# Three plain fp32 query chunks multiplied in high and low parts instead

## The chip, the cores and the metric

The kernel runs on the 8 cores of one Trainium2 chip, one program for all, with no exchange between cores. The metric is the device time of one execution in microseconds, that of the slowest core. Each core has TensorE (PE in the rows, PEld for its weight loads), VectorE (DVE), ScalarE (ACT), GpSimd (POOL) and SyncE (SP, which here only issues DMAs).

## The reference, cut to what matters

One layer of a decoder: a norm, one wide input projection, attention in three head groups beside a causal convolution with a gate, a merge, and an MLP, for 512 prompt rows and 8 sample rows. The change touches the query projection only:

```python
xn = rmsnorm(x, norm1_g)
proj = xn @ w_in
q, k, v, glu, gates = jnp.split(proj, [QKV_WIDTH, 2 * QKV_WIDTH, 3 * QKV_WIDTH, 3 * QKV_WIDTH + 2 * CONV_CH], axis=-1)
q = rmsnorm(q.reshape(B, T, 3, 8, 64), q_norm_g[:, None, :])
```

A core computes 65 query rows (64 of the prompt, one of a sample): for each of the 3 head groups a product of 65 x 1024 by 1024 x 512.

## The kernel before, in words

**Chunks.** All weights are cut on the host into 76 chunks of 128 x 2048 fp32 (1 MB). A list `ORDER` (lines 77 to 89) sets the one order in which every engine goes through them: chunks 0 to 4 are GLU, then 5 and 6 the two halves of query group 0, 7 GLU 5, **8 first half of query group 1**, 9 GLU 6, **10 its second half**, 11 GLU 7, **12 first half of query group 2**, 13 KV 0, **14 its second half**, 15 KV 1, 16 the first gate chunk, 17 KV 2, and so on: KV, gates, output projections, w_o, and 32 chunks of the MLP.

**Two ways to multiply.** A GLU or query chunk is used as it came: `glu_chunk` (L522) and `q_chunk` (L562) multiply fp32 by fp32, from the raw buffer. Every other chunk is split. ScalarE copies the raw chunk into a rounded `w_high` (`split_high`, L746), VectorE subtracts to get `w_low` (`split_low`, L955), and TensorE forms three products in fp32r: high by high, low by high, high by low. `row_chunk` does it for chunks with 512 columns: 8 matmuls on `w_high` (L586, L587), then the short jobs of `amid`, then 4 on `w_low` (L591). `kv_chunk` does it for KV chunks in two tiles of 16 matmuls on `w_high` (L538, L539) and 8 on `w_low` (L543). The normed input has high and low parts too (`x_high`, `x_low`), made once by chunk 3.

**Buffers.** Five raw buffers go round (two more join at chunks 33 and 34), three `w_high` and two `w_low`. SP loads chunk c into a raw buffer once its last holder is done with it: `low_done` of a split chunk (VectorE has read it), `chunk_done` of a plain one (TensorE has). The loads are issued in order of the chunks; from chunk 12 on, one copy of a cache part from HBM to HBM follows each load (L477).

**What each engine does at a chunk.** At chunk e, once TensorE is done with it, ScalarE runs `jobs(e)`, `split_high(e + 3)` and `later(e)` (at a KV chunk `later` goes ahead of the split), and VectorE runs `jobs(e)`, `split_low(e + 2)`, `later(e)`. Both are queues in order. What they have there around the change:

- VectorE: the GLU gate (L980); at chunks 4, 5, 6, 8, 10, 17, 19 and 21 a sum of the convolution over its taps (two L1171 and one L1174); at the second half of a query group the sums of squares (L1013); at chunk 14 the norms of the queries (three L1115).
- ScalarE: sigmoids (L782); at a second half of a query group two copies out of PSUM (`q_tok` and `q_sq`, both L768); for each KV chunk two copies out of PSUM and `rstd` (L750, L752), which wait for a matmul of TensorE (`k_mean`, L625) that sits amid the chunk after it: for KV 0, amid chunk 14.
- TensorE: behind chunk 15 the normed queries of groups 0 and 1 are transposed (L600), each after its L1115.

```python
            for e in range(CHUNKS):
                jobs(e)
                split_low(e + LOW)
                later(e)
```

Of the kernel before, what the change touches and what calls it, by code (L numbers as in the profile page):

```python
# [72 lines left out]
GLU, Q, KV, CONV, GATE, ATTN, MERGE, FF1, FF2 = "glu", "q", "kv", "conv_out", "gate", "attn_out", "w_o", "ff1", "ff2"  # L73
# [3 lines left out]
ORDER = [(GLU, n, 0) for n in range(5)]  # L77
# [12 lines left out]
CHUNKS = len(ORDER)  # L90
AT = {chunk: c for c, chunk in enumerate(ORDER)}
KV_AT = [AT[KV, j, 0] for j in range(PAIRS * G)]
KV_END = KV_AT[-1]
SPLIT_INDEX = [sum(kind not in (GLU, Q) for kind, _, _ in ORDER[:c]) for c in range(CHUNKS)]

# [73 lines left out]
def raw_buffers():  # L171

    free, held, fills, out = list(range(RAW)), {}, {}, []
    for c in range(CHUNKS):
        if c in RAW_MORE:
            free.insert(0, RAW + RAW_MORE.index(c))
        b = free.pop(0)
        free.append(b)
        fills[b] = fills.get(b, 0) + 1
        out.append((b, fills[b], held.get(b)))  # L180
        held[b] = c
    return out


RAW_BUFFER = raw_buffers()


def is_split(c):
    return ORDER[c][0] not in (GLU, Q)


def build_step(nc, weights, xt, x_own, consts, norm1_gain, params, q_gain, cache_k, cache_v, state, y, k_out, v_out, u_out,
               k_copy, v_copy, state_copy):
    ctx = ExitStack()
    with ctx:
        def sem(name):
            return ctx.enter_context(nc.semaphore(name))
# [3 lines left out]
        def place(name, shape, dt, at):  # L201
            size = 4
            for n in shape[1:]:
                size *= n
            assert BASE + at + size <= LIMIT, (name, at, size)
            return nc.alloc_sbuf_tensor_at(name, shape, dt, offset=BASE + at), (at + size + 31) // 32 * 32
# [75 lines left out]
        c_high, at = place("c_high", [P, KT, ROWS], F32R, at)  # L282
        c_low, at = place("c_low", [P, KT, ROWS], F32R, at)
# [17 lines left out]
        gate_0, _ = place("gate_0", [ROWS, 2, HALF], F32, QT0)  # L301
        gate_1, _ = place("gate_1", [ROWS, 2, HALF], F32, QBD0)
        gates = (gate_0, gate_1)
        merged, _ = place("merged", [ROWS, D], F32, VT0)
# [22 lines left out]
        def acc(*key):  # L327
            return ps[:, ACC[key] % ACC_BANKS, :]
# [4 lines left out]
        def by_tile(buffer):  # L333

            return buffer[:, :].rearrange("p (k t c) -> p k t c", k=KT, t=2)

        def by_row(buffer):

            return buffer[:, :].rearrange("p (k c) -> p k c", k=4)
# [31 lines left out]
        x_high_done, x_low_done = sem("x_high_done"), sem("x_low_done")  # L371
# [6 lines left out]
        c_gain, c_sig, c_act_done, c_high_done, c_low_done = sem("c_gain"), sem("c_sig"), sem("c_act_done"), sem("c_high_done"), sem("c_low_done")  # L378
# [11 lines left out]
        attn_high_done, attn_low_done = sem("attn_high_done"), sem("attn_low_done")  # L390
# [45 lines left out]
        def _(sp):  # L436
            def load(c):
                b, _, held = RAW_BUFFER[c]

                if held is not None:  # L440
                    if is_split(held):
                        sp.wait_ge(low_done, SPLIT_INDEX[held] + 1)
                    else:
# [45 lines left out]
        def _(pe):  # L489
            def open_acc(*key):  # L490

                if ACC[key] >= ACC_BANKS:
                    pe.wait_ge(*acc_read(*ACC_ORDER[ACC[key] - ACC_BANKS]))
# [9 lines left out]
            def glu_chunk(c, n):  # L503

                b, fill, _ = RAW_BUFFER[c]
                w = by_tile(raw[b])
                for tile in range(2):
                    if c > 0 or tile > 0:
                        pe.wait_ge(raw_full[b], 16 * fill)
                    open_acc(GLU, n, tile)  # L510
                    for k in range(KT):

                        if n == 0:
                            x = x_gain[:, k, :]
                            if tile == 0:
                                pe.wait_ge(x_gained, k + 1)
                                pe.wait_ge(first_tile[k // 4], 16)
                        else:
                            x = xn[:, 0, k, GLU_AT:GLU_AT + GLU_N]
                            if n == 1 and tile == 0:  # L520
                                pe.wait_ge(x_norm, k + 1)
                        mm = pe.matmul(acc(GLU, n, tile)[:, 0:GLU_N], w[:, k, tile, :], x, start=k == 0, stop=k == KT - 1)  # L522
                    if tile == 0:
                        amid(c)
                mm.then_inc(chunk_done, 1)

            def kv_chunk(c, j):

                x_set = int(j % G > 0)
                s = SPLIT_INDEX[c]  # L530
                w_high, w_low = by_tile(high[s % HIGH]), by_tile(low[s % LOW])
                pe.wait_ge(x_low_done, 2)
                pe.wait_ge(high_done, s + 1)
                for tile in range(2):
                    out = acc(KV, j, tile)[:, 0:XC]
                    open_acc(KV, j, tile)
                    for k in range(KT):
                        pe.matmul(out, w_high[:, k, tile, :], x_high[:, x_set, k, :], start=k == 0, stop=False)  # L538
                        pe.matmul(out, w_high[:, k, tile, :], x_low[:, x_set, k, :], start=False, stop=False)  # L539
                    if tile == 0:  # L540
                        pe.wait_ge(low_done, s + 1)
                    for k in range(KT):
                        mm = pe.matmul(out, w_low[:, k, tile, :], x_high[:, x_set, k, :], start=False, stop=k == KT - 1)  # L543
                    if tile == 0:
                        amid(c)
                mm.then_inc(chunk_done, 1)

            x_own_high, x_own_low = (x[:, 1, :, OWN_AT:OWN_AT + ROWS] for x in (x_high, x_low))
            operands = {CONV: (c_high, c_low), GATE: (x_own_high, x_own_low),
                        ATTN: (attn_high, attn_low), MERGE: (m_high, m_low), FF1: (h_high, h_low), FF2: (hid_high, hid_low)}  # L550

            def q_chunk(c, n, half):
# [15 lines left out]
            def row_chunk(c, kind, n, half):  # L568

                s = SPLIT_INDEX[c]  # L570
                w_high, w_low = by_row(high[s % HIGH]), by_row(low[s % LOW])
                rows_high, rows_low = operands[kind]

                ready, value = {CONV: (c_low_done, 1), GATE: (x_low_done, 2), ATTN: (attn_low_done, 1),
                                MERGE: (m_low_done, half + 1), FF1: (h_low_done, half + 1), FF2: (hid_low_done, n + 1)}[kind]
                pe.wait_ge(ready, value)
                if kind == FF2:

                    out, k0, first, last = ps[0:ROWS, SCORE_BANK + half, :], 4 * n, n == 0, n == D_FF // HALF - 1
                else:  # L580
                    out, k0, first, last = acc(kind, n)[0:ROWS, :], 4 * half, half == 0, half == 1 or kind == ATTN
                    if first:
                        open_acc(kind, n)
                pe.wait_ge(high_done, s + 1)
                for k in range(4):
                    pe.matmul(out, rows_high[:, k0 + k, :], w_high[:, k, :], start=first and k == 0, stop=False)  # L586
                    pe.matmul(out, rows_low[:, k0 + k, :], w_high[:, k, :], start=False, stop=False)  # L587
                amid(c)
                pe.wait_ge(low_done, s + 1)
                for k in range(4):  # L590
                    mm = pe.matmul(out, rows_high[:, k0 + k, :], w_low[:, k, :], start=False, stop=last and k == 3)  # L591
                mm.then_inc(chunk_done, 1)
# [97 lines left out]
            def amid(e):  # L690
                for job in AMID[e]:
                    short(job)
# [22 lines left out]
            for c, (kind, n, half) in enumerate(ORDER):  # L715
                if kind == GLU:
                    glu_chunk(c, n)
                elif kind == KV:
                    kv_chunk(c, n)
                elif kind == Q:  # L720
                    q_chunk(c, n, half)
                else:
                    row_chunk(c, kind, n, half)
                behind(c)
# [3 lines left out]
        def _(act):  # L728
# [9 lines left out]
            def split_high(c):  # L738

                if c < CHUNKS and is_split(c):  # L740
                    s = SPLIT_INDEX[c]
                    b, fill, _ = RAW_BUFFER[c]
# [204 lines left out]
        def _(dve):  # L947
            def split_low(c):

                if c < CHUNKS and is_split(c):  # L950
                    s = SPLIT_INDEX[c]
                    dve.wait_ge(high_done, s + 1)
# [442 lines left out]
```

## Time and profile before

| what | us |
|---|---|
| runs of the kernel before | 329.67 and 361.16, median 345.42 |
| profiled execution | 330.38 |
| its span on the slowest core (core 3) | 328.6 |
| spans of the 8 cores | 323.2 to 328.6 |
| TensorE busy | 306.9 (93%) |
| VectorE busy | 243.4 (74%) |
| ScalarE busy | 190.1 (58%) |

The page of the profile has a header with the span, busy times of the engines, the span in 40 slices with the granted clock of TensorE and what the DMA engines moved, the chain of work that ended last, and the costliest groups of instructions. The timeline of an engine lists its instructions by start and duration; a wait stands in brackets, with what ended it. A matmul record overlaps the next one, so the step between starts is the price of one, not its duration; an fp32 matmul leaves two records.

### The profile page before, as it was taken

How to read it: one execution, taken by the hardware profiler on the slowest of the kernel's cores; microseconds unless marked ns; L12 is line 12 of the kernel's file. 1: busy time of each engine (PE TensorE's matmuls, PEld its weight loads, DVE VectorE, ACT ScalarE, POOL GpSimd, SP SyncE). 2: the span in 40 equal slices, each digit the busy share in tenths (PEclk: the TensorE clock that was granted, in tenths of full speed). 3: DMA queues.
4: the chain of work that ended last, by engine and by line, in shares of the span. 5: the costliest groups of instructions: out<-in, count | busy, mean ns of one | idle time of the engine just before them, and what ended most of it. 6: DMA issues, size and time to landing. Idle time of an engine off the chain costs nothing.

```text
span 328.6 us, 4638 instructions; the slowest of 8 cores (323.2 to 328.6 us)
## 1 busy us (share of the span) xinstructions
PE 306.9 (93%) x1787; PEld 225.6 (69%) x1787; DVE 243.4 (74%) x231; ACT 190.1 (58%) x231; POOL 21.1 (6%) x32
## 2 busy tenths in 40 slices
PE   0797999999999999989999999999999999998996
PEld 0696857777799997969998667565556555554553
DVE  0664799663988977866445986998997987777675
ACT  1334510345457465664448687867599877668751
POOL 2000030020103003000220200000000000000000
PEclk9999999999999999999999999999999999999999
DMA  6999998999999999999799999999999999999951
GB/s 136 306 329 334 331 330 306 276 289 276 259 283 267 217 283 275 230 282 251 186 247 257 294 228 270 270 321 339 345 345 337 346 341 340 347 338 302 330 202 32
DMA packets 16479, 92.65 MB, mean 282 GB/s; under 512 B 2278, under 2 KB 4647, under 8 KB 6474
## 3 DMA queue, kind: packets, MB, share of 16 engines
q1 hardware_dynamic: 14844, 89.47, 90.3%
q10 hardware_dynamic: 1102, 1.76, 2.2%
q0 software_dynamic: 512, 1.13, 1.0%
q8 instruction: 14, 0.23, 0.3%
q14 instruction: 7, 0.06, 0.1%
HBM read 91.22 MB, written 8.06 MB: 302 GB/s over the span
## 4 chain that ended last, share of the span: by engine, by line
PE 41%; DMA 16%; DVE 9%; ACT 5%; issue 3%; DVEq 0%; ACTq 0%
DMA w_raw<-weights 16%; PE ps L586 6%; PE ps L591 6%; PE ps L587 6%; PE ps L538 5%; PE ps L543 5%; PE ps L539 5%; DVE w_low L955 5%; ACT w_high L746 3%; PE ps L625 1%; PE ps L705 1%; DVE c_act L1143 1%; PE ps L712 1%; PE ps L643 1%; PE ps L658 1%
## 5 line engine op out<-in xcount | busy, mean ns | idle before, releaser
L955 DVE TENSOR_TENSOR w_low<-w_raw,w_high 128x2048 fp32r<-128x2048 f32 x49 | 111.7, 2290 | 19.1 <-ACT w_high L746 11.0
L746 ACT ACTIVATE w_high<-w_raw 128x2048 fp32r<-128x2048 f32 x49 | 93.3, 1910 | 19.3 <-DMA w_raw<-weights 14.1
L538 PE MATMUL ps<-x_high,w_high 128*128 128x258 f32 x192 | 49.3, 294 | 1.0 <-ACT gate L768 1.0
L539 PE MATMUL ps<-x_low,w_high 128*128 128x258 f32 x192 | 47.2, 283 | 0.0
L538 PEld LDWEIGHTS ps<-x_high,w_high 128*128 128x128 f32 x192 | 36.3, 189 | 2.1 <-ACT gate L768 1.2
L539 PEld LDWEIGHTS ps<-x_low,w_high 128*128 128x128 f32 x192 | 36.4, 189 | 0.7 <-issue 0.5
L522 PEld LDWEIGHTS ps<-xn,w_raw 128*128 128x128 f32 x224 | 30.8, 189 | 3.1 <-issue 2.6
L522 PE MATMUL ps<-xn,w_raw 128*128 128x158 f32 x224 | 31.8, 299 | 0.8 <-ACT glu_sig L782 0.8
L750 ACT ACTIVATE rstd<-ps,stat 128x258 f32<-128x258 f32 x14 | 6.7, 477 | 37.4 <-PE ps L625 30.5
L543 PE MATMUL ps<-x_high,w_low 128*128 128x258 f32 x192 | 27.1, 284 | 0.0
L586 PE MATMUL ps<-w_high,h_high 128*65 128x512 f32 x64 | 25.5, 398 | 0.5 <-DVE h_low L959 0.5
L586 PE MATMUL ps<-w_high,hid_high 128*65 128x512 f32 x64 | 25.2, 394 | 0.0
L587 PE MATMUL ps<-w_high,h_low 128*65 128x512 f32 x64 | 25.2, 393 | 0.0
L587 PE MATMUL ps<-w_high,hid_low 128*65 128x512 f32 x64 | 25.1, 393 | 0.0
L543 PEld LDWEIGHTS ps<-x_high,w_low 128*128 128x128 f32 x192 | 24.7, 189 | 0.2 <-DVE w_low L955 0.2
L562 PE MATMUL ps<-w_raw,xn 128*65 128x512 f32 x48 | 21.6, 592 | 0.0
L591 PE MATMUL ps<-w_low,h_high 128*65 128x512 f32 x64 | 17.6, 397 | 1.9 <-DVE w_low L955 1.8
L1171 DVE TENSOR_TENSOR prod<-u,par 128x1024 f32<-128x1024 f32 (+1 forms) x16 | 18.6, 1202 | 0.1
L591 PE MATMUL ps<-w_low,hid_high 128*65 128x512 f32 x64 | 17.7, 398 | 0.9 <-DVE w_low L955 0.9
L1174 DVE TENSOR_REDUCE c_all<-prod 128x64 f32<-128x1984 f32 x8 | 17.8, 2220 | 0.3
L955 DVE TENSOR_TENSOR w_low<-w_raw_x_low,w_high 128x2048 fp32r<-128x2048 f32 x7 | 16.0, 2283 | 1.2 <-ACT w_high L746 1.2
L522 PE MATMUL ps<-x_gain,w_raw 128*128 128x158 f32 x32 | 7.2, 392 | 9.7 <-DVE x_gain L1195 9.7
(175 smaller groups left out, 463.4 us busy)
## 6 DMA issues: line engine op xcount, KB each, us to landing
w_raw<-weights SPq DMA_DIRECT2D x62, 1024.0 KB, 14.7
w_raw_x_low<-weights SPq DMA_DIRECT2D x7, 1024.0 KB, 14.2
w_raw_x_high<-weights SPq DMA_DIRECT2D x6, 1024.0 KB, 14.6
xn<-xt SPq DMA_DIRECT2D x4, 516.0 KB, 9.8
k_copy<-cache_k SPq DMA_DIRECT2D x8, 256.0 KB, 16.2
v_copy<-cache_v SPq DMA_DIRECT2D x8, 256.0 KB, 16.3
k_copy<-cache_k SPq DMA_DIRECT2D x4, 255.5 KB, 10.2
v_copy<-cache_v SPq DMA_DIRECT2D x4, 255.5 KB, 17.4
```

The source lines that it names most:

```text
L522: mm = pe.matmul(acc(GLU, n, tile)[:, 0:GLU_N], w[:, k, tile, :], x, start=k == 0, stop=k == KT - 1)
L538: pe.matmul(out, w_high[:, k, tile, :], x_high[:, x_set, k, :], start=k == 0, stop=False)
L539: pe.matmul(out, w_high[:, k, tile, :], x_low[:, x_set, k, :], start=False, stop=False)
L543: mm = pe.matmul(out, w_low[:, k, tile, :], x_high[:, x_set, k, :], start=False, stop=k == KT - 1)
L562: mm = pe.matmul(out, xn[:, 1, k0 + k, OWN_AT:OWN_AT + ROWS], w[:, k, :], start=half == 0 and k == 0, stop=half == 1 and k == 3)
L586: pe.matmul(out, rows_high[:, k0 + k, :], w_high[:, k, :], start=first and k == 0, stop=False)
L587: pe.matmul(out, rows_low[:, k0 + k, :], w_high[:, k, :], start=False, stop=False)
L591: mm = pe.matmul(out, rows_high[:, k0 + k, :], w_low[:, k, :], start=False, stop=last and k == 3)
L746: act.activation(high[s % HIGH][:, :], raw[b][:, :], ACT.Copy).then_inc(high_done, 1)
L955: dve.tensor_tensor(low[s % LOW][:, :], raw[RAW_BUFFER[c][0]][:, :], high[s % HIGH][:, :].bitcast(F32), ALU.subtract).then_inc(low_done, 1)
L1171: dve.tensor_tensor(prod[:, :, t0:t0 + taps], windows(u[:, t, u0:u0 + OWN], taps), by_tap, ALU.mult).then_inc(prod_done, 1)
L1174: dve.tensor_reduce(c_tiles[:, t, 0:OWN], prod[:, :, :], AX.X, ALU.add).then_inc(conv_sum, 1)
```

## The change

Chunks 10, 12 and 14 (query group 1's second half and both halves of group 2) are taken out of the plain chunks. `is_split` now says so, and with it ScalarE and VectorE split them, TensorE runs `row_chunk` for them, SP frees their raw buffers at `low_done`, and every later split chunk takes another place among the `w_high` and `w_low` buffers. Chunks 5, 6 and 8 stay plain.

```diff
+PLAIN_Q = [(Q, 0, 0), (Q, 0, 1), (Q, 1, 0)]
+
+
+def is_split(c):
+    return ORDER[c][0] != GLU and ORDER[c] not in PLAIN_Q
+
+
-SPLIT_INDEX = [sum(kind not in (GLU, Q) for kind, _, _ in ORDER[:c]) for c in range(CHUNKS)]
+SPLIT_INDEX = [sum(is_split(b) for b in range(c)) for c in range(CHUNKS)]
...
-def is_split(c):
-    return ORDER[c][0] not in (GLU, Q)
...
-            operands = {CONV: (c_high, c_low), GATE: (x_own_high, x_own_low),
+            operands = {Q: (x_own_high, x_own_low), CONV: (c_high, c_low), GATE: (x_own_high, x_own_low),
...
-                ready, value = {CONV: (c_low_done, 1), GATE: (x_low_done, 2), ATTN: (attn_low_done, 1),
+                ready, value = {Q: (x_low_done, 2), CONV: (c_low_done, 1), GATE: (x_low_done, 2), ATTN: (attn_low_done, 1),
...
-                elif kind == Q:
+                elif not is_split(c):
                     q_chunk(c, n, half)
```

## Rows read from the trace of the kernel before

**Rows 1.** The page: header, granted clock and bandwidth in 40 slices.

```profile
span 328.6 us, 4638 instructions; the slowest of 8 cores (323.2 to 328.6 us)
...
PEclk9999999999999999999999999999999999999999
...
GB/s 136 306 329 334 331 330 306 276 289 276 259 283 267 217 283 275 230 282 251 186 247 257 294 228 270 270 321 339 345 345 337 346 341 340 347 338 302 330 202 32
```

**Rows 2.** The chain that ended last: start, us, what.

```profile
85.62 0.61 DVE q_tok L1115
...
190.21 0.23 PE ps L587
...
191.83 0.93 PE ps L591 x4
...
247.58 15.60 DMA w_raw<-weights
```

**Rows 3.** Timeline of PE: start, us, line, out and in, count, [idle before].

```profile
9.72 4.84 PE L522 MATMUL ps<-x_gain,w_raw 128*128 128x158 f32 x16 [9.72 <-DVE x_gain L1195]
...
58.69 3.60 PE L562 MATMUL ps<-w_raw,xn 128*65 128x512 f32 x8
62.12 4.46 PE L522 MATMUL ps<-xn,w_raw 128*128 128x158 f32 x32
66.42 3.60 PE L562 MATMUL ps<-w_raw,xn 128*65 128x512 f32 x8
...
69.97 0.28 PE L539 MATMUL ps<-x_low,w_high 128*128 128x258 f32 x1
...
71.78 1.12 PE L543 MATMUL ps<-x_high,w_low 128*128 128x258 f32 x8
...
75.61 1.88 PE L562 MATMUL ps<-w_raw,xn 128*65 128x512 f32 x4
...
77.33 0.60 PE L625 MATMUL ps<-sq,cst 128*128 128x258 f32 x2
...
79.82 0.28 PE L539 MATMUL ps<-x_low,w_high 128*128 128x258 f32 x1
...
86.37 0.44 PE L600 MATMUL ps<-cst,q_tok 65*128 65x65 f32 x4 [0.17 <-DVE q_tok L1115]
```

**Rows 4.** Timeline of DVE, 55 to 87 us, same columns.

```profile
55.96 2.28 DVE L1171 TENSOR_TENSOR prod<-u,par 128x1024 f32<-128x1024 f32 x2
...
60.41 0.31 DVE L980 TENSOR_TENSOR u<-ps,glu_sig 128x158 f32<-128x158 f32 x1
63.50 0.68 DVE L1013 TENSOR_REDUCE stat<-q_sq 65x8 f32<-65x512 f32 x1 [2.77 <-ACT q_sq L768]
64.10 2.28 DVE L1171 TENSOR_TENSOR prod<-u,par 128x1024 f32<-128x1024 f32 x2
...
68.78 2.28 DVE L955 TENSOR_TENSOR w_low<-w_raw,w_high 128x2048 fp32r<-128x2048 f32 x1
70.98 0.17 DVE L1009 COPY par<-u 128x8 f32<-128x8 f32 x1
...
82.63 2.39 DVE L955 TENSOR_TENSOR w_low<-w_raw,w_high 128x2048 fp32r<-128x2048 f32 x1
```

**Rows 5.** Timeline of ACT, 51 to 82 us, same columns.

```profile
51.15 0.30 ACT L782 ACTIVATE glu_sig<-ps 128x158 f32<-128x158 f32 x1 [3.16 <-PE ps L522]
58.94 0.30 ACT L782 ACTIVATE glu_sig<-ps 128x158 f32<-128x158 f32 x1 [7.48 <-PE ps L522]
...
63.29 1.91 ACT L746 ACTIVATE w_high<-w_raw 128x2048 fp32r<-128x2048 f32 x1
...
77.97 0.48 ACT L750 ACTIVATE rstd<-ps,stat 128x258 f32<-128x258 f32 x1 [1.49 <-PE ps L625]
```

**Rows 6.** Busy by stage: us, busy of each engine, PEclk, DMA share, GB/s.

```profile
150.00:160.00 10.00, 9.78 (x77) 9.07 (x77) 3.85 (x5) 5.56 (x12) 1.71 (x4) 1.00 0.80 228
```

**Rows 7.** SP's queue: the issue of the load into the first added raw buffer.

```profile
158.63 0.34 SPq L448 DMA_DIRECT2D w_raw_x_low<-weights  x1
```

## The prediction

> **What bounds the kernel now.** I read the page first, then the chain that ended last, then the timelines of TensorE, VectorE and ScalarE from 50 to 90 us, where the three changed chunks lie, then the busy time by stage and SP's queue for what comes behind.
>
> The page gives a span of 328.6 us and a granted clock of 9 tenths or more in every slice [rows 1]. The bandwidth line shows two halves: from slice 27 on the DMA engines move some 340 GB/s, slice after slice, and before that, from slice 8 to 26, mostly 220 to 290 [rows 1]. So the end is bound by loading weights. The chain says the same: from 247.58 us on its long pieces are loads, the first of 15.60 us [rows 2]. Up to there the chain runs through TensorE's matmuls, with short detours over VectorE. The DMA engines have slack for the last time between 150 and 160 us (share 0.80, 228 GB/s, [rows 6]). At 158.63 the first of two extra raw buffers is loaded [rows 7], which waits for TensorE to be done with chunk 27, and after it the DMA engines no longer rest. So by as much as the change moves TensorE's end of chunk 27, it moves the whole loading tail. The question is what chunk 16 and later see.
>
> **The change part by part.** *TensorE.* A plain query chunk takes 62.12 - 58.69 = 3.43 us [rows 3]. A split one has 12 matmuls of the same 512 columns, and the gate chunks show their price: from 190.21 to 191.83 there are seven steps, 0.231 us each, and four on the low part take 0.93 [rows 2]. That is 8 x 0.231 + 0.93 = 2.78 us, a saving of 0.65 per chunk and 1.95 for three. The one thing not shown is an accumulation that begins in fp32 and ends in fp32r, as group 1's now does. The nearest row is the 0.60 of a short fp32 matmul pair beside fp32r work [rows 3]; I bound it at 0 (the types only alternate) and 0.6 a time, and take 0, as neighbours of both types follow each other without a gap. A gain from it is excluded: as many columns pass.
>
> *ScalarE* gets three more `w_high` of 1.91 us [rows 5]. That for chunk 10 stands behind the sigmoid of 51.15, so it ends near 53.4; for chunk 12 behind that of 58.94, ending near 61.1; for chunk 14 behind GLU 7's sigmoid, at some 67 to 70 us. ScalarE waited 7.48 us before 58.94 [rows 5], so idle time covers the first two; behind the third it has only to wait for TensorE. Nothing for this.
>
> *VectorE* gets three more `w_low`. One holds the queue for 70.98 - 68.78 = 2.20 us [rows 4]. Here the cover ends:
>
> - `w_low` of chunk 10 starts where the convolution sum of 55.96 stood, since its `w_high` is ready at 53.4. It ends near 58.2, and TensorE wants it at 58.69 + 8 x 0.231 = 60.5: in time. The convolution sum moves to 58.16, and as it takes 60.41 - 55.96 = 4.45, the gate of GLU 6 to 62.61.
> - Before, VectorE then waited 2.77 us for ScalarE's `q_sq` [rows 4]. That wait swallows the 2.2. Chunk 10 ends 0.65 earlier, so `q_sq` does too, and the sums of L1013 start at 62.85 instead of 63.50.
> - `w_low` of chunk 12 follows at 63.45 and ends at 65.7. Chunk 11 ends at 58.69 + 2.78 + 4.30 = 65.77 (its own 4.30 is 66.42 - 62.12, [rows 3]), so chunk 12 finds it ready and ends at 68.55, 1.30 ahead of before (69.85: the second matmul of KV 0 is at 69.97, one step of 0.12 behind the first).
> - But the next convolution sum now starts at 65.65 instead of 64.10, and behind it and a gate stands `w_low` of KV 0, which starts 68.78 - 64.10 = 4.68 later [rows 4]: at 70.33, complete at 72.6. Before, it was complete at 71.06 and TensorE wanted it at 71.78 [rows 3], with 0.7 to spare. Now TensorE wants it at 68.55 + 1.93 = 70.48. It stands for 2.1 us.
>
> So the wait that appears is KV 0's for its own low part. From there to the end of KV 0 took 75.61 - 71.78 = 3.83, so KV 0 now ends near 76.5, 0.9 late. `w_low` of chunk 14 runs ahead of that end, so it costs nothing; with 0.65 saved again chunk 14 ends at 79.95 against 79.70 before (79.82 less one step, [rows 3]): 0.25 late.
>
> *What hangs on KV 0.* Its `k_mean` sits amid chunk 14: behind 2 of the 4 plain matmuls, 77.33 - 75.61 = 1.72 after its start [rows 3], and now behind 8 split ones, 1.85 after it. So `rstd`, at 77.97 before [rows 5], starts 0.9 + 0.13 = 1.0 late. Behind it on ScalarE's queue stand `w_high` of chunk 16, then the copies of query group 2 out of PSUM; VectorE waits for those, then makes `w_low` of chunk 16 (82.63, [rows 4]), then norms the queries (a piece of the chain at 85.62, [rows 2]). TensorE's transposes of the queries behind chunk 15 waited 0.17 us for that norm already [rows 3]. This chain has no spare, so the gate chunk 16 begins 1.0 us late, though KV 1 itself ends only 0.25 late.
>
> *Loads.* Raw buffers of chunks 10, 12 and 14 come free earlier (at 58.2, 65.7 and about 75.4 instead of 62.1, 69.9 and 79.7), that of KV 0 1.5 later. Loads of chunks 17 and 19 so go out 3 to 4 us earlier, together with the copies behind them. No engine waits for a load between 50 and 90 us in the timelines, so this gains nothing, and the copies only move.
>
> **Sum.** Saved 1.95, lost 2.1 by standing at KV 0 (with rounding 0.25 late behind chunk 14), lost 0.75 more by the query chain, which is 1.0 late: + 1.0 us from chunk 16 on, carried to chunk 27 and through the tail. From there to the end every wait of TensorE hangs on work that TensorE itself released, so it shifts along. 330.38 + 1.0 = 331.4 us. That is against the profiled execution (328.6 span and 1.8 around it); the two runs shown lie at 329.67 and 361.16, so their median is near neither, and the forecast is for an execution like the profiled one.
>
> **The rivals.** *The saving passes whole.* If `w_low` of KV 0 is not late, TensorE gains 1.95: 328.4. For it speaks that the new low parts of chunks 10 and 12 come in time; against it that VectorE's queue has no wait left between 56 and 72 us once the 2.77 are used. It needs 2.1 us that I don't see.
>
> *The late microsecond is caught up.* If the query chain has slack I took for none, or the tail is bound by DMAs alone from further ahead (19 and 20 come earlier), the end stays: 330.4. For it: the DMA engines have a share near 1 in most stages; against it: the 0.80 at 150 to 160 us [rows 6].
>
> *Slower by the clock.* Should the new 2.1 us of standing let TensorE's clock fall from 2.4 to 1.2 GHz until the end of chunk 14, the 3.83 us of KV 0 behind the wait and the 3.45 of chunk 14 would double: 331.4 + 7.3 = 338.7. It decides at 72.6 us. Against it: the granted clock is full in every slice, also behind the idle 9.72 us at the start [rows 1, 3]. The Trainium skill, page "TensorE: Matmul & The Clock Gate", section "Why this matters for your kernels", warns of just this: gaps between bursts of matmuls put the clock back to half. By that rule the change could cost what this rival says; no row of this trace shows such a fall.
>
> *Slower by bare splitting.* If nothing covers ScalarE's and VectorE's additions, they cost 3 x 1.91 + 3 x 2.20 - 1.95 = 10.4: 340.8. This needs both queues full from 50 to 80 us, against waits of 7.48 and 2.77 [rows 4, 5].
>
> **How the numbers follow.** The forecast 0.55, with its own range of 330.0 to 333.0 (0.5 for the chain, 1 for what two executions differ, 0.6 for the mixed accumulation). Caught up 0.20, whole saving 0.13, clock 0.04, bare splitting 0.04, something unseen 0.04. The range 327.5 to 334.5 holds the first three with the same spread and leaves the slow ones out. The bound of 2% is 6.6 us, about what a measurement of this kernel tells from no change; the first three lie within it, so same 0.90, slower 0.08, faster 0.02.
>
> **What would show it.** In the profile after: 12 matmuls of 0.23 us each, 0.65 shorter in sum, in place of L562 at each of chunks 10, 12 and 14; a wait of about 2 us of L543 on `w_low` near 70.5; L1013 of group 1 without its wait of 2.77; the query transposes behind chunk 15 with a wait near 1 us on L1115, and the load into the extra buffer at about 159.6. I am wrong if L543 has no such wait, if the extra buffer is loaded before 158, if the clock falls, or if the loads near 90 us come to be waited for.

## The result and the profile after

The changed kernel takes 332.03 us (median of 25 runs), the kernel before 330.19 (median of 24, the two shown first among them; of those, the one at 361.16 was a disturbed run, and such runs are left out of the comparison). The ratio is 1.0055 with a 95% interval of 1.0039 to 1.0072: slower by 1.8 us, between 1.3 and 2.4. That is within 2%, on the slow side.

The new code stands 3 lines lower, so L955 is L958, L522 is L525, and so on. The slowest core of the profile is core 6. First the page after: header, granted clock, bandwidth.

```profile
span 329.5 us, 4673 instructions; the slowest of 8 cores (325.4 to 329.5 us)
...
PEclk9999999998999999999999999999999999999999
...
GB/s 127 327 322 327 341 341 307 268 275 293 264 277 229 221 275 262 276 272 225 149 260 261 237 238 275 316 311 339 346 342 340 343 334 340 345 338 321 331 219 32
```

The tail is as before (the 340 GB/s of [rows 1]). New is one digit: the clock of slice 9, from 74.1 to 82.4 us, is 8. The timelines say what lies there. VectorE after, from chunk 8 to KV 1 (start, duration, line, [idle before]):

```profile
55.57 2.28 DVE L958 TENSOR_TENSOR w_low<-w_raw,w_high 128x2048 fp32r<-128x2048 f32 x1
...
62.23 0.31 DVE L983 TENSOR_TENSOR u<-ps,glu_sig 128x158 f32<-128x158 f32 x1
62.45 0.67 DVE L1016 TENSOR_REDUCE stat<-q_sq 65x8 f32<-65x512 f32 x1
63.05 2.27 DVE L958 TENSOR_TENSOR w_low<-w_raw,w_high 128x2048 fp32r<-128x2048 f32 x1
65.25 2.28 DVE L1174 TENSOR_TENSOR prod<-u,par 128x1024 f32<-128x1024 f32 x2
...
69.93 2.28 DVE L958 TENSOR_TENSOR w_low<-w_raw,w_high 128x2048 fp32r<-128x2048 f32 x1
```

There is the queue of [rows 4] with two low parts more, and no bracket any more: the wait of 2.77 us before L1013 is used up, and KV 0's low part, the last row, is complete at 72.2. TensorE after, from chunk 10 to the gate chunk 16:

```profile
58.05 0.50 PE L589 MATMUL ps<-w_high,x_high 128*65 128x512 f32 x1
58.39 0.40 PE L590 MATMUL ps<-w_high,x_low 128*65 128x512 f32 x1
...
60.94 4.47 PE L525 MATMUL ps<-xn,w_raw 128*128 128x158 f32 x32
65.14 0.50 PE L589 MATMUL ps<-w_high,x_high 128*65 128x512 f32 x1
...
68.00 0.28 PE L541 MATMUL ps<-x_high,w_high 128*128 128x258 f32 x1
...
72.26 1.23 PE L546 MATMUL ps<-x_high,w_low 128*128 128x258 f32 x8 [2.18 <-DVE w_low L958]
73.33 0.28 PE L541 MATMUL ps<-x_high,w_high 128*128 128x258 f32 x1
73.45 0.28 PE L542 MATMUL ps<-x_low,w_high 128*128 128x258 f32 x1
...
74.18 0.42 PE L542 MATMUL ps<-x_low,w_high 128*128 128x258 f32 x1
74.39 0.42 PE L541 MATMUL ps<-x_high,w_high 128*128 128x258 f32 x1
...
77.71 0.40 PE L589 MATMUL ps<-w_high,x_high 128*65 128x512 f32 x1
...
88.01 0.43 PE L603 MATMUL ps<-cst,q_tok 65*128 65x65 f32 x4 [0.64 <-DVE q_tok L1118]
```

Three things are to be seen. TensorE stands 2.18 us for KV 0's low part. From 73.6 on the same matmuls follow each other in 0.21 us and no longer in 0.12. And the query transposes wait 0.64 us where nothing of that size stood before. The stage in single microseconds shows that the steps of 0.21 are the clock's lower level, 1.2 of 2.4 GHz (busy of each engine; the third number from the right is the granted clock):

```profile
70.00:72.00 2.00, 0.08 (x1) 0.00 (x0) 2.00 (x2) 1.79 (x1) 0.00 (x0) 1.00 1.10 295
...
74.00:75.00 1.00, 1.00 (x6) 1.00 (x6) 0.62 (x1) 0.00 (x0) 1.00 (x1) 0.50 0.81 205
75.00:76.00 1.00, 1.00 (x7) 1.00 (x6) 0.00 (x0) 0.00 (x0) 1.00 (x2) 0.50 1.00 352
76.00:77.00 1.00, 1.00 (x7) 1.00 (x7) 0.00 (x0) 0.00 (x0) 0.43 (x1) 0.50 1.13 336
```

But it isn't so on every core. The same view of 72 to 80 us on cores 4 and 6:

```profile
72.00:80.00 8.00, 7.12 (x47) 6.05 (x48) 5.53 (x5) 1.95 (x5) 4.08 (x2) 1.00 0.97 282
...
72.00:80.00 8.00, 7.74 (x42) 6.93 (x43) 4.61 (x5) 0.78 (x3) 4.06 (x2) 0.79 0.96 291
```

All eight cores stand 2.0 to 2.2 us at KV 0; on five (1, 2, 3, 6, 7) the clock falls behind it, on three it stays. The cores reach this stage up to two microseconds apart, so I measure each core against itself: from ScalarE's sigmoid of GLU 6, which stands ahead of everything that changes, to the issue of the load into the first extra raw buffer. Below this is the **distance**. Before it is 158.63 - 58.94 = 99.7 [rows 5, 7], the same on all cores within 0.04. After, core 6 has 160.86 - 58.41 = 102.45:

```profile
58.41 0.30 ACT L785 ACTIVATE glu_sig<-ps 128x158 f32<-128x158 f32 x1 [5.41 <-PE ps L525]
```

```profile
160.86 0.34 SPq L451 DMA_DIRECT2D w_raw_x_low<-weights  x1
```

On the cores with a full clock it is 100.9 (+ 1.2 us), on those with a fall 102.4 (+ 2.7). The fall so costs 1.5 us.

### The profile page after: what moved, and what is told of

Its sections match the earlier page's. It is cut to its first block, busy times and chain, and to the rows that moved or that the text cites. A ratio compares the mean times of both kernels' runs of the same rounds, so it can differ in the third digit from the quotient of the medians.

```text
span 329.5 us, 4673 instructions; the slowest of 8 cores (325.4 to 329.5 us)
## 1 busy us (share of the span) xinstructions
PE 305.7 (93%) x1799; PEld 228.5 (69%) x1799; DVE 250.2 (76%) x234; ACT 196.0 (59%) x234; POOL 23.4 (7%) x32
## 4 chain that ended last, share of the span: by engine, by line
PE 49%; DMA 11%; DVE 8%; ACT 4%; issue 2%; DVEq 0%; ACTq 0%
DMA w_raw<-weights 11%; PE ps L594 8%; PE ps L589 8%; PE ps L590 8%; PE ps L541 5%; PE ps L546 5%; PE ps L542 5%; DVE w_low L958 3%; ACT w_high L749 2%; PE ps L628 1%; PE ps L708 1%; DVE c_act L1146 1%; PE ps L715 1%; PE ps L646 1%; PE ps L603 1%
## 5 line engine op out<-in xcount | busy, mean ns | idle before, releaser
L958 DVE TENSOR_TENSOR w_low<-w_raw,w_high 128x2048 fp32r<-128x2048 f32 x52 | 118.7, 2289 | 16.7 <-ACT w_high L749 8.1
L749 ACT ACTIVATE w_high<-w_raw 128x2048 fp32r<-128x2048 f32 x52 | 99.1, 1911 | 15.7 <-DMA w_raw<-weights 11.5
L542 PE MATMUL ps<-x_low,w_high 128*128 128x258 f32 x192 | 48.4, 288 | 0.0
L541 PEld LDWEIGHTS ps<-x_high,w_high 128*128 128x128 f32 x192 | 37.2, 194 | 1.9 <-ACT gate L771 1.2
L542 PEld LDWEIGHTS ps<-x_low,w_high 128*128 128x128 f32 x192 | 37.3, 194 | 0.3
L525 PEld LDWEIGHTS ps<-xn,w_raw 128*128 128x128 f32 x224 | 30.8, 189 | 2.7 <-issue 2.1
L525 PE MATMUL ps<-xn,w_raw 128*128 128x158 f32 x224 | 31.8, 299 | 0.8 <-ACT glu_sig L785 0.8
L589 PE MATMUL ps<-w_high,x_high 128*65 128x512 f32 x44 | 18.3, 415 | 0.0
L590 PE MATMUL ps<-w_high,x_low 128*65 128x512 f32 x44 | 17.3, 394 | 0.0
L958 DVE TENSOR_TENSOR w_low<-w_raw_x_low,w_high 128x2048 fp32r<-128x2048 f32 x7 | 16.0, 2285 | 1.5 <-ACT w_high L749 1.4
```

The source lines that it names most:

```text
L749: act.activation(high[s % HIGH][:, :], raw[b][:, :], ACT.Copy).then_inc(high_done, 1)
L958: dve.tensor_tensor(low[s % LOW][:, :], raw[RAW_BUFFER[c][0]][:, :], high[s % HIGH][:, :].bitcast(F32), ALU.subtract).then_inc(low_done, 1)
```

## The experiments

The distances of all kernels in one table; the time in us is the ratio's distance from 1 times the median of the kernel before in the same comparison.

| kernel | distance, clock full | cores with a fall, distance there | ratio, 95% interval | us |
|---|---|---|---|---|
| before | 99.7 | none | | |
| changed | 100.9 | 5, 102.4 | 1.0055 (1.0039 to 1.0072) | + 1.8 |
| e1 wait filled | 100.9 | none | 1.0040 (1.0014 to 1.0067) | + 1.3 |
| e2 before, low part late | 102.3 | 4, 103.8 | 1.0140 (1.0105 to 1.0175) | + 4.6 |
| e3 sum moved | 98.5 | none | 0.9988 (0.9963 to 1.0013) | - 0.4 |
| e4 before, sum moved | 99.7 | none | 1.0005 (0.9982 to 1.0028) | + 0.2 |
| e5 sum moved, order turned | 97.6 | none | 0.9957 (0.9936 to 0.9978) | - 1.4 |
| e6 changed, order turned | 99.3 | 2, 100.9 | 1.0018 (1.0001 to 1.0034) | + 0.6 |
| e7 chunk 14 only | 99.8 | none | 1.0020 (1.0004 to 1.0037) | + 0.7 |
| e8 before, order turned | 99.0 | none | 0.9991 (0.9977 to 1.0005) | - 0.3 |

**e1: the wait filled with matmuls.**

```diff
+                    if tile == 0 and j == 0:
+                        for k in range(18):
+                            pe.matmul(ps[:, SCORE_BANK + 1, 0:XC], w_high[:, k % KT, 0, :], x_high[:, x_set, k % KT, :], start=k == 0, stop=k == 17)
                     if tile == 0:
                         pe.wait_ge(low_done, s + 1)
```

> The changed kernel with 18 more matmuls of 258 columns (0.12 us each, 2.2 us in all) on TensorE between KV 0's high part and its wait for the low part, into a PSUM bank that nothing uses then; VectorE is as late as before. Theory A (the wait at KV 0 costs 1 us, and the clock falls on most cores because TensorE stands): the clock stays full from 72 to 80 us on all cores, low part still starts near 72.3, and the time lies about 1 us above the kernel before (331.2 where before is 330.2), 0.8 below the changed kernel. Rival B (the clock falls for another reason, such as query chunks in two number formats or the rest of the program): it falls on most cores here too and the time is that of the changed kernel, 332.0. Rival C (the matmuls of the fill are not hidden by the wait): more than 332.5.

The filler (L545) ends where the low part (L549) begins, and that lies 13.85 us behind the sigmoid of GLU 6, as it does without the filler (72.26 - 58.41):

```profile
69.44 2.33 PE L545 MATMUL ps<-x_high,w_high 128*128 128x258 f32 x18
71.78 1.22 PE L549 MATMUL ps<-x_high,w_low 128*128 128x258 f32 x8
72.84 0.28 PE L541 MATMUL ps<-x_high,w_high 128*128 128x258 f32 x1
72.96 0.29 PE L542 MATMUL ps<-x_low,w_high 128*128 128x258 f32 x1
```

The steps stay at 0.12 and the granted clock is 1.00 on all eight cores. The distance is that of the changed kernel's cores with a full clock. So it was the standing that brought the clock down, and the lateness of VectorE by itself costs 1.2 us. The times alone wouldn't show it: + 1.3 is 0.5 under the changed kernel, and the two intervals overlap.

**e2: the wait without the change.** On the kernel before:

```diff
+                    if c == AT[KV, 0, 0]:
+                        for i, n in enumerate((CHUNK, 576)):
+                            dve.tensor_tensor(low[s % LOW][:, 0:n], raw[RAW_BUFFER[c][0]][:, 0:n], high[s % HIGH][:, 0:n].bitcast(F32),
+                                              ALU.subtract).then_inc(again_done, 1)
+                            dve.wait_ge(again_done, i + 1)
```

> The kernel before, all query chunks plain, with VectorE held up by about 3.1 us ahead of KV 0's low part (the same subtraction once more over all columns and once over 576). Theory A: TensorE stands for 3.1 - 0.7 = 2.4 us, the clock falls behind it on some or most cores, and the extra raw buffer is loaded 2.4 to 3.9 us later; time + 2.4 to + 3.9, so 332.6 to 334.1. Rival B (a wait alone doesn't bring the clock down): granted clock full from 72 to 80 us on all cores, + 2.4 us or less. Rival D (the tail hides a late chunk 27): the time stays within 0.5 us of the kernel before.

TensorE stands 2.3 us on all eight cores (2.29 on core 3, below), and on four of them the clock falls:

```profile
73.59 1.97 PE L544 MATMUL ps<-x_high,w_low 128*128 128x258 f32 x8 [2.29 <-DVE w_low L961]
75.35 0.42 PE L539 MATMUL ps<-x_high,w_high 128*128 128x258 f32 x1
75.57 0.42 PE L540 MATMUL ps<-x_low,w_high 128*128 128x258 f32 x1
```

No query chunk is split here, so the number formats have no part in it. Distances grow by 2.6 and 4.1; the time, that of the slowest core, by 4.6 (3.5 to 5.8), more than the 3.9 at which I had ended, but the interval holds the 4.1.

**e3 and e4: one convolution sum out of the way**, on the changed kernel and on the one before.

```diff
-CONV_SUM_AT = [4, 5, 6, 8, 10, 17, 19, 21]
+CONV_SUM_AT = [4, 5, 6, 8, 12, 17, 19, 21]
```

> The changed kernel with the fifth convolution sum of VectorE (4.45 us) moved from chunk 10 to chunk 12, behind the low parts of KV 0 and chunk 14. Theory A: KV 0's low part is ready near 68.2, TensorE doesn't stand, the clock stays full, the saving of 1.95 us passes to the end: 328.3 where before is 330.2 (ratio 0.994). Rival D (the tail is set by DMAs that don't follow TensorE): within 0.5 us of the kernel before. Rival E (the moved sum makes something else late, KV 1's low part or the query norms): no better than the changed kernel less 1 us, 331.

> The control of the run with the sum moved: the kernel before with the same convolution sum moved from chunk 10 to chunk 12, all query chunks plain. Theory A: KV 0's low part had 0.7 us to spare there, so nothing changes: 330.2, within 0.5. Rival E: if the sum is what matters by itself and not the splitting, this gains as much as the run with both does.

In e3 nobody stands at KV 0 and no clock falls, but I had counted too much: the distance shrinks by 1.2, not by 1.95. KV 1 does begin 2.0 us earlier: 78.49 - 59.71 = 18.78 us behind the sigmoid of GLU 6 instead of 79.70 - 58.94 = 20.76.

```profile
59.71 0.30 ACT L785 ACTIVATE glu_sig<-ps 128x158 f32<-128x158 f32 x1 [5.68 <-PE ps L525]
...
80.94 0.59 ACT L771 ACTIVATE q_sq<-ps 65x512 f32<-65x512 f32 x1
```

```profile
78.49 0.28 PE L541 MATMUL ps<-x_high,w_high 128*128 128x258 f32 x1
...
81.58 0.39 PE L541 MATMUL ps<-x_high,w_high 128*128 128x258 f32 x1
...
85.36 0.44 PE L603 MATMUL ps<-cst,q_tok 65*128 65x65 f32 x4 [0.64 <-DVE q_tok L1118]
```

Then the query chain, which the expectation had left out, takes 0.8 back. About 0.3 goes inside KV 1: the accumulators go round four PSUM banks, so its second tile (81.58) needs the bank of query group 2, which ScalarE's copy `q_sq` frees at 80.94 + 0.59 = 81.53. The other 0.5 goes at the query transposes (the row of L603). By its time alone, - 0.4 (- 1.2 to + 0.4), e3 can't be told from rival D; e5 below can.

e4 changes nothing, as expected: the sum was in nobody's way as long as two low parts fewer stood ahead of KV 0's.

**e6, e8 and e5: the query chain.** At KV 0 ScalarE makes the high part of chunk 16 first and takes the k norm after it: on the changed kernel (e6), on the one before (e8), and together with the moved sum (e5).

```diff
-                if ORDER[e][0] == KV:
+                if ORDER[e][0] == KV and e != AT[KV, 0, 0]:
                     later(e)
```

> The changed kernel with only ScalarE's order at KV 0 turned round (the high part of chunk 16 ahead of the k norm); the convolution sum stays at chunk 10. Theory A, mended: TensorE still stands 2.1 us at KV 0 and the clock still falls on most cores, but the query transposes wait no longer; 0.75 us less than the changed kernel, so about 1.0 above the kernel before (ratio 1.003). Rival E (the query chain is no price of its own, the transposes would only wait for something else): as the changed kernel, 1.0055.

> The control of the two runs with ScalarE's order turned round: the kernel before with that alone. The transposes waited 0.17 us there, so 0 to 0.2 us gained, ratio 0.9995 to 1.000. If it gains more than 0.5 us, the order is worth something by itself and the two runs must be read against this one.

> The changed kernel with the convolution sum moved to chunk 12 and, on ScalarE at KV 0, the high part of chunk 16 copied ahead of the k norm instead of behind it, while ScalarE would wait for k_mean. Theory A, mended: with the sum moved alone the query chain behind KV 0 stayed 0.65 us late at the transposes and gave away 0.8 of the 1.95 saved; here the transposes find their queries ready, chunk 16 begins 1.95 to 2.2 us earlier than before, the extra raw buffer is loaded as much earlier, time - 2 us (ratio 0.994). Rival D (the tail is set by DMAs and gives nothing back to an early chunk 27): ratio 0.998 to 1.000, like the run with the sum moved alone, though the buffer is loaded 2 us earlier.

In e6 the transposes no longer wait, and the distance falls by 1.6 against the changed kernel at the same level of the clock; KV 0's wait is still there (2.13 us in the profile of core 0), and on two cores, not on most, the clock falls. But the control e8 gains 0.7 us of distance, more than the 0.5 that I had set as the mark. So the query chain already cost 0.7 before the change, and of e6's 1.6 nearly a half belongs to the order by itself. e5 has both: no fall, a distance 2.1 shorter, and 0.9957 of the time before, the fastest of all and better than either kernel given. The time gains 1.4, not the 2 forecast. Against e8, its own control, its distance gains 1.3. So most of the 1.95 that three split chunks save reaches chunk 27 once VectorE and ScalarE stand out of the way; of the rest, about 0.2 goes inside KV 1 and 0.4 at the transposes, which still wait 0.17 us for L1118 here and not at all in e8.

**e7: only chunk 14 split.**

```diff
-PLAIN_Q = [(Q, 0, 0), (Q, 0, 1), (Q, 1, 0)]
+PLAIN_Q = [(Q, 0, 0), (Q, 0, 1), (Q, 1, 0), (Q, 1, 1), (Q, 2, 0)]
```

> Only chunk 14 split, chunks 10 and 12 plain. VectorE has room for this low part, so TensorE doesn't stand at KV 0 and the clock stays full. Theory A, mended: chunk 14 and KV 1 end 0.65 us earlier, but k_mean sits 0.13 us deeper in chunk 14, so the query chain is 0.1 late and the transposes wait 0.8: nothing gained, ratio 1.000 within 0.001. Rival F (what counts is the sum of TensorE's work): 0.65 us gained, ratio 0.998.

```profile
86.95 0.43 PE L603 MATMUL ps<-cst,q_tok 65*128 65x65 f32 x4 [0.65 <-DVE q_tok L1118]
87.56 0.43 PE L603 MATMUL ps<-cst,q_tok 65*128 65x65 f32 x4 [0.17 <-DVE q_tok L1118]
```

The distance grows by 0.13, which is what `k_mean` sits deeper. TensorE's saved 0.65 us are lost as in e3: 0.3 inside KV 1, 0.5 at the transposes (the first row). The time lies 0.1 to 1.2 above before: rival F is out. With 1.0020 it is more than the 0.001 either way that I had allowed, and more than the distance says.

**e9 and e10: the changed and the filled kernel side by side once more.**

> The changed kernel as it is, on the same chip as the filled one beside it. Theory A: the clock falls on some of the 8 cores right behind KV 0's wait (5 of 8 in the first profile, 2 to 4 in two other kernels with that wait); on the others chunk 27 comes 1.2 us later than before, on those 2.7 later; time + 1.3 to + 2.3 us (ratio 1.004 to 1.007).

> The filled kernel once more beside the changed one. Theory A: no core's clock falls, chunk 27 comes 1.2 us later than before on all 8, and the time lies 0.4 to 1.0 us under the changed kernel. Rival B: it equals the changed kernel and some cores fall.

These gave 1.0018 (0.9987 to 1.0049) and 1.0038 (1.0011 to 1.0064): the filled kernel came out above the changed one and not below it, and the intervals overlap, so as times they settle nothing. The kernel before itself took 334.7 us in that comparison, and TensorE's clock was lowered over long stretches that have nothing to do with KV 0: in e9, all eight cores have 0.86 or 0.87 from 40 to 60 us. A slower TensorE comes later to KV 0 and stands there less (0.57 us on core 2 of e9), so on six of the cores the effect under study was not there to be compared. Cores 0 and 1 of e9 came to KV 0 at a full clock and stood 2.06 us; their clock didn't fall, and their distances are 100.9 and 100.8.

What these two runs were to give, the clocks of the other executions give. A fall behind KV 0 leaves a core with a mean clock of 0.993 to 0.995 over the whole execution, as on the five cores of the changed kernel's profile; its other three have 0.998 to 1.000. The number of cores at 0.995 or less in each execution that the comparisons keep:

| kernel | executions | cores of 8 at 0.995 or less |
|---|---|---|
| changed | 20 | 3 to 7 |
| e2 before, low part late | 5 | 4 to 7 |
| e6 changed, order turned | 11 | 0 to 6, 4 on average |
| e1 wait filled | 9 | 0 to 2 |
| e3, e4, e5, e7, e8 (no wait at KV 0) | 45 | 0 to 2 |
| before, in the same comparisons | 46 | 0 to 2 |

A mean doesn't say where in the execution a core's clock fell, and 0 to 2 cores stand low without the wait too. But the many come with the wait and go with it, in every comparison but that of e9 and e10.

## Why the prediction was right or wrong

- *What bounds the kernel*: right in the main. Distances to chunk 27 that differ by - 2.1 to + 4.1 us come out as times in nearly the same order, and every interval holds its kernel's distance, in e3, e5 and e7 only at its lower end (where cores differ, it holds a value between the two groups or at them). Of the kernels in which no core falls, the measured time lies 0.4 to 0.8 us above what the distance gives in e3, e5, e7 and e8, and 0.1 and 0.2 in e1 and e4. Where this comes from isn't settled. From the load into the extra buffer to a core's end it takes 165.9 us on core 0 and 170.3 on core 6 of the same execution of the kernel before, so the tail differs from core to core and doesn't only shift with that load.
- *TensorE's saving*: right. From the sigmoid of GLU 6 to that of GLU 7, a stretch that holds chunk 10, it is 66.62 - 58.94 = 7.68 us before and 65.45 - 58.41 = 7.04 after: 0.64 saved, 0.65 forecast. The three together save the 2.0 us by which KV 1 begins earlier in e3.

```profile
66.62 0.30 ACT L782 ACTIVATE glu_sig<-ps 128x158 f32<-128x158 f32 x1 [1.42 <-PE ps L522]
```

```profile
65.45 0.30 ACT L785 ACTIVATE glu_sig<-ps 128x158 f32<-128x158 f32 x1 [1.43 <-PE ps L525]
```

  The change of number format, which I had bounded at 0 to 0.6 a time and taken at 0, has no price that these rows show. The first step of a split chunk behind a GLU chunk is 58.39 - 58.05 = 0.34 and not 0.23, so chunk 10 seems to take 60.94 - 58.05 = 2.89. But its first record only starts earlier, 0.36 ahead of the sigmoid instead of 58.94 - 58.69 = 0.25, and the GLU chunk behind takes 65.14 - 60.94 = 4.20 instead of 4.30.
- *VectorE's queue, the wait at KV 0, the query chain*: right in place, and nearly in size. Forecast 2.1 us of standing, seen 2.03 to 2.20; L1013's wait gone, as forecast; forecast 1.0 late at chunk 16, seen 1.2 on the cores with a full clock. Half of the difference is the low part's eight matmuls, which take 73.33 - 72.26 = 1.07 us behind the standing and 0.96 before; the rest is a low part up to 0.2 later than forecast. One wait the forecast left out, that of KV 1's second tile for the PSUM bank of the queries; it changes no sum, as the chain behind it sets the start of chunk 16.
- *The clock*: wrong, and this is the step that failed. The sum held no term for it; "slower by the clock" had 0.04 and a price of 7.3 us, and "if the clock falls" stood among the signs of being wrong. It fell on five of eight cores, at the place and behind the wait that the rival named. It cost 1.5 there and not 7.3, since it was back before KV 0 ended and chunk 14 ran at full speed. My argument against it was that the granted clock was full in every slice of the trace before, also behind the idle 9.72 us at the start [rows 1, 3]. The second half misread a row that I had shown: there 16 matmul records take 4.84 us, of which 0.3 is waiting, and 16 of the same shape a little later take 2.32. TensorE was at half its pace behind the idle start, though the column of the granted clock has 1.00 there:

```profile
16.20 2.32 PE L522 MATMUL ps<-x_gain,w_raw 128*128 128x158 f32 x16
```

  The first half held for the slowest core alone. Core 4 of the same execution showed a fall, behind a wait of 2.00 us for `x_mean`:

```profile
27.50 0.70 PE L610 MATMUL ps<-sq,cst 128*128 128x258 f32 x2 [2.00 <-DVE sq L967]
```

```profile
28.00:29.00 1.00, 1.00 (x6) 0.97 (x6) 0.00 (x0) 0.73 (x2) 0.00 (x0) 0.66 1.04 352
29.00:30.00 1.00, 1.00 (x6) 1.00 (x5) 0.00 (x0) 0.98 (x2) 0.00 (x0) 0.50 0.89 328
```

  The rule that the forecast weighed against the trace decided: the Trainium skill, page "TensorE: Matmul & The Clock Gate", section "Why this matters for your kernels", warns that gaps between bursts of matmuls put the clock back to half. The trace agrees, with a granted clock of 0.50 behind the standing, on some cores and not on others. The page speaks of longer gaps than these; here 2.0 to 2.3 us were enough, and the measurement decides.
- *The time*: + 1.0 was forecast, + 1.8 (1.3 to 2.4) measured. Of the 0.8 between them 0.2 is the later chunk 16; the rest fits the cores on which the clock fell, between the 1.2 and the 2.7 of the two groups. That 332.03 still lies in the forecast's own 330.0 to 333.0 is luck: with the rival's price for the same fall it would not. "The saving passes whole" and "caught up" fell, and so did "bare splitting": chunks 10 and 12 had their parts in time.

Left open: why the clock falls on some cores and not on others behind the same wait (its length doesn't decide: 2.03 us on core 7, which falls, 2.20 on core 4, which doesn't), and the half microsecond between distance and time.

## What to carry to other kernels

Work taken off the engine that bounds a stage is worth only what the engines that feed it can follow: here three splits of 2.2 us on VectorE ate 1.95 us saved on TensorE, though VectorE was only 74% busy. A short new wait of TensorE should be priced twice, once for the standing and once for the clock behind it, and the evidence for the second is to be looked for on all cores, not on the slowest alone, and in the steps of the matmuls themselves behind every wait that is there already. And a feeder's work can be cheap to reorder: moving one sum by two chunks and turning one pair on ScalarE made of a loss of 0.55% a gain of 0.43%.

## What the hardware showed unexpectedly

VectorE and GpSimd hold each other up. In e3 GpSimd scales the queries in 3.34 us instead of 1.28, beginning beside a low part of VectorE, and the moved sum's two products behind that low part take 3.38 us and not the 2.28 of [rows 4]:

```profile
70.31 2.39 DVE L958 TENSOR_TENSOR w_low<-w_raw,w_high 128x2048 fp32r<-128x2048 f32 x1 [0.42 <-ACT w_high L749]
72.62 3.38 DVE L1174 TENSOR_TENSOR prod<-u,par 128x1024 f32<-128x1024 f32 x2
```

```profile
70.51 3.34 POOL L1218 TENSOR_TENSOR q_tok<-q_tok,gain_q 65x512 f32<-65x512 f32 x1
...
81.18 1.28 POOL L1218 TENSOR_TENSOR q_tok<-q_tok,gain_q 65x512 f32<-65x512 f32 x1 [7.33 <-ACT q_tok L771]
```

The Trainium skill, page "GPSIMD Engine Reference", section "Specifications", says that GpSimd shares its SBUF interfaces with VectorE and contends with its instructions that have two SBUF inputs; these rows agree. They look like taking turns: GpSimd ends at 73.85, about 1.28 behind the end of the low part near 72.6, and the products end at 76.00, about 2.28 behind GpSimd. Whether it costs this kernel anything wasn't tried.
